# Expert rows added onto the residual by indirect DMAs, with the combine weights inside the gated product

## The diff under test

The combine weights are computed ahead of the lists. The product that makes the lists has a second half of columns, which gives each list row its weight (w_of), and is done in float32 behind the first gate product instead of between its halves. The product of silu and up on VectorE takes that weight as a scalar. The plain gathers and VectorE's adds are replaced by indirect DMAs with an add onto x2: eight over the outputs of the first 15 experts, issued once expert 14's rows are stored, and four over the last expert's rows. Rows that a transfer has nothing for point at a row of zeros. Row indices are computed during the first expert. ScalarE evicts both halves of the last Y, and the split of one tail chunk moves behind the pT evictions.

```diff
-    y_d = nc.dram_tensor("expert_out_scratch", (NE * P, D), F32).ap()
+    LAST_ROWS = (NE - 1) * P
+    y_d = nc.dram_tensor("expert_out_scratch", (LAST_ROWS + 1, D), F32).ap()
+    y_last_d = nc.dram_tensor("last_expert_out_scratch", (P + 1, D), F32).ap()
...
@@ SyncE, end of the experts
-            rows_out(1, NE // 2 - 1)
+            for n in range(2):
+                wait_read(sp, ("Y", 1, n), it=NE // 2 - 1)
+            sp.dma_start(y_last_d[0:P, :], Y[1][:]).then_inc(last_out, 16)
...
@@ GpSimd, before the experts
+            pool.memset(zeros[:], 0.0).then_inc(zeros_set, 1)
+            pool.wait_ge(zeros_set, 1)
+            for t, row in ((y_d, LAST_ROWS), (y_last_d, P), (y_over_d, OVER_ROWS)):
+                pool.dma_start(t[row].rearrange("(a b) -> a b", a=4), zeros[:]).then_inc(zeros_out, 16)
...
@@ GpSimd, behind its last gather of X
+            pool.wait_ge(rows_ready, 1)
+            pool.wait_ge(zeros_out, 48)
+            pool.wait_ge(Y_out[0], 16 * (NE // 2))
+            pool.wait_ge(Y_out[1], 16 * (NE // 2 - 1))
+            for k in range(2):
+                for i in range(T):
+                    if k > 0:
+                        pool.wait_ge(yg_in[i], 16)
+                    pool.indirect_dma_start(x2[:, i, :], None, y_d,
+                                            bass.IndirectOffsetOnAxis(slot_i[:, k, i:i + 1].bitcast(U32), 0),
+                                            compute_op=ALU.add).then_inc(yg_in[i], 16)
+            for i in range(T):
+                pool.wait_ge(yg_in[i], 32)
...
-            for s in range(2):
-                pool.wait_ge(Y_out[s], 16 * (NE // 2))
+            pool.wait_ge(last_out, 16)
             for i in range(T):
-                for k in range(2):
-                    pool.indirect_dma_start(yg[i][k][:], None, y_d,
-                                            bass.IndirectOffsetOnAxis(slot_i[:, k, i:i + 1].bitcast(U32), 0))\
-                        .then_inc(yg_in[i], 16)
+                pool.wait_ge(yg_in[i], 32)
+                pool.indirect_dma_start(x2[:, i, :], None, y_last_d,
+                                        bass.IndirectOffsetOnAxis(last_i[:, i:i + 1].bitcast(U32), 0),
+                                        compute_op=ALU.add).then_inc(yg_in[i], 16)
...
@@ ScalarE, last expert and behind it
                 act.activation(Y[par][:, 0:HALF], b[:], copy).then_inc(free_of(("Y", par, 0)), 1)
+                if last:
+                    b = wait_full(act, ("Y", "last", 1), it=it)
+                    act.activation(Y[par][:, HALF:], b[:], copy).then_inc(free_of(("Y", par, 1)), 1)
...
-            hi_part(C_TAIL + 2)
...
                 act.activation(pT_hi[:, k, :], b[:], copy).then_inc(pT_hi_ready, 1)
+            hi_part(C_TAIL + 2)
...
@@ VectorE
+            for k in range(2):
+                for i in range(T):
+                    dve.tensor_scalar(in_tile[:, k, i, 1, :], iota_f[:, 0:TL], tile_at[:, k, i:i + 1],
+                                      combine_w[:, k, i:i + 1], ALU.is_equal, ALU.mult).then_inc(weight_marks, 1)
             lo_part(C_MOE + 3)
+            b = wait_full(dve, "lists")
+            step(dve.tensor_copy(w_of[:], b[:, TL:2 * TL]))
+            dve.tensor_copy(token_of[:], b[:, 0:TL]).then_inc(free_of("lists"), 1)
...
-                dve.tensor_tensor(he[:], b[:], sil[:], ALU.mult).then_inc(free_of(("U", par)), 1)
+                w_now = w_of[:, 4 * (2 * it + par):4 * (2 * it + par) + 1] if isinstance(it, int) else \
+                    w_of[:, bass.ds(it * 8 + 4 * par, 1)]
+                dve.scalar_tensor_tensor(out=he[:], in0=b[:], scalar=w_now, in1=sil[:],
+                                         op0=ALU.mult, op1=ALU.mult).then_inc(free_of(("U", par)), 1)
...
-            for i in range(T):
-                dve.wait_ge(yg_in[i], 32)
-                step(dve.scalar_tensor_tensor(out=x2[:, i, :], in0=yg[i][0][:], scalar=combine_w[:, 0, i:i + 1],
-                                              in1=x2[:, i, :], op0=ALU.mult, op1=ALU.add))
-                dve.scalar_tensor_tensor(out=x2[:, i, :], in0=yg[i][1][:], scalar=combine_w[:, 1, i:i + 1],
-                                         in1=x2[:, i, :], op0=ALU.mult, op1=ALU.add).then_inc(x3_ready, 1)
...
@@ TensorE
-                        ins = pe.matmul(b[:, 0:TL], in_row[:, k, i, :], in_tile[:, k, i, :], start=(n == 1),
+                        pe.wait_ge(weight_marks, n)
+                        ins = pe.matmul(b[:, 0:2 * TL], in_row[:, k, i, :],
+                                        in_tile[:, k, i].rearrange("p a t -> p (a t)"), start=(n == 1),
                                         stop=(n == 2 * T))
...
-            up_or_gate(("G", "first"), C_MOE, 0, 0, between=all_lists)
+            up_or_gate(("G", "first"), C_MOE, 0, 0)
+            all_lists()
...
             for i in range(T):
-                pe.wait_ge(x3_ready, i + 1)
+                pe.wait_ge(yg_in[i], 48)
```

## What the kernel has to compute

```python
# h: (512, 1024); top-1 group of 4, then top-2 of its 4 experts: every token has 2 of 16 experts
combine = onehot(group) * within_group_softmax * gate_group      # (512, 16), two nonzeros a row
y = 0
for e in range(16):
    he = silu(h @ w_gate[e]) * (h @ w_up[e])                      # 1024 -> 512
    y = y + combine[:, e:e + 1] * (he @ w_down[e])                # 512 -> 1024
x = x + y
gate = sigmoid(rms_norm(x, norm_ple) @ w_ple_gate)                # the tail
x = x + gate * (p @ w_ple_proj)
return rms_norm(x, norm_final)
```

## Baseline

| | us |
|---|---|
| median of three runs | 767.25 |
| lowest, highest | 766.26, 768.66 |
| the profiled execution, its time | 766.23 |
| its span | 764.5 |
| busy in it: PE, DVE, ACT, POOL | 714.8, 531.8, 417.8, 93.9 |
| last store of expert rows issued | 687.00 |
| last add onto the residual starts | 706.63 |

### Profiler output for the unedited kernel

One profiled execution on the slowest core, in us unless ns is written; L12 is line 12 of the kernel. 1 busy time (PEld: TensorE's weight loads), 2 busy tenths in 40 slices (PEclk: granted clock), 3 DMA queues, 4 the chain that ended last, 5 costly groups with the idle time before them and its releaser, 6 DMA issues.

```text
span 764.5 us, 9665 instructions
## 1 busy us (share of the span) xinstructions
PE 714.8 (93%) x3423; PEld 599.2 (78%) x3423; DVE 531.8 (70%) x593; ACT 417.8 (55%) x454; POOL 93.9 (12%) x128
## 2 busy tenths in 40 slices
PE   3999999999999999999569999999999999978994
PEld 3888888888888888888458888888888888856783
DVE  4849486453365525844569999999999999966625
ACT  6482933452344342133237787777877778852713
POOL 2040411110011123000041100000000000004101
PEclk9999999999999999999669999999999999988998
DMA  8831314223122375243547999999999999787002
GB/s 241 272 112 56 111 56 143 92 97 110 56 82 97 125 270 169 96 181 141 190 133 307 379 408 408 415 408 418 418 416 414 417 410 415 319 307 266 5 1 110
DMA packets 57170, 173.33 MB, mean 227 GB/s; under 512 B 8080, under 2 KB 27056, under 8 KB 44720
## 3 DMA queue, kind: packets, MB, share of 16 engines
q1 hardware_dynamic: 47856, 146.67, 50.3%
q10 hardware_dynamic: 5824, 13.63, 4.8%
q0 software_dynamic: 3456, 12.58, 4.6%
HBM read 156.10 MB, written 16.78 MB: 226 GB/s over the span
## 4 chain that ended last, share of the span: by engine, by line
PE 82%; DVE 6%; DMA 4%; ACT 3%; issue 3%; POOL 1%; SPq 0%; POOLq 0%; DVEq 0%; ACTq 0%
PE bank L1629 25%; PE bank L1631 25%; PE bank L1630 25%; PE bank L1857 2%; DMA raw<-in_w_in_dram 1%; PE bank L1738 1%; PE bank L1891 1%; ACT whi L878 1%; PE bank L1726 1%; DVE wlo L1188 1%; DMA yg<-expert_out_scratch,slot_i 1%; PE bank L1782 1%; DMA h_scratch<-h 1%; PE bank L1728 1%; PE bank L1727 1%
## 5 line engine op out<-in xcount | busy, mean ns | idle before, releaser
L1188 DVE TENSOR_TENSOR wlo<-raw,whi 128x2048 fp32r<-128x2048 f32 x127 | 290.4, 2296 | 65.1 <-ACT whi L878 56.8
L878 ACT ACTIVATE whi<-raw 128x2048 fp32r<-128x2048 f32 x127 | 244.4, 1924 | 80.4 <-PE bank L1631 73.4
L1629 PE MATMUL bank<-hT_hi,whi 128*128 128x512 f32 x256 | 103.2, 403 | 4.1 <-DVE hT_lo L1212 4.1
L1629 PE MATMUL bank<-whi,XT_hi 128*128 128x512 f32 x256 | 103.9, 406 | 1.7 <-DVE XT_lo L1485 1.5
L1630 PE MATMUL bank<-hT_lo,whi 128*128 128x512 f32 x256 | 101.5, 396 | 0.0
L1631 PE MATMUL bank<-hT_hi,wlo 128*128 128x512 f32 x256 | 101.4, 396 | 0.0
L1631 PE MATMUL bank<-whi,XT_lo 128*128 128x512 f32 x256 | 101.0, 395 | 0.0
L1630 PE MATMUL bank<-wlo,XT_hi 128*128 128x512 f32 x256 | 100.9, 394 | 0.0
L1629 PEld LDWEIGHTS bank<-hT_hi,whi 128*128 128x128 f32 x256 | 49.3, 192 | 15.2 <-issue 4.5
L1629 PEld LDWEIGHTS bank<-whi,XT_hi 128*128 128x128 f32 x256 | 48.9, 191 | 11.5 <-DVE XT_lo L1485 1.9
L1631 PEld LDWEIGHTS bank<-hT_hi,wlo 128*128 128x128 f32 x256 | 49.1, 192 | 10.6
(11 more groups left out here) (261 smaller groups left out, 1245.0 us busy)
## 6 DMA issues: line engine op xcount, KB each, us to landing
raw<-in_w_exp_gate_dram SPq DMA_DIRECT2D x32, 1024.0 KB, 10.6
raw<-in_w_exp_up_dram SPq DMA_DIRECT2D x32, 1024.0 KB, 9.1
raw<-in_w_exp_down_dram SPq DMA_DIRECT2D x32, 1024.0 KB, 9.9
raw<-in_w_in_dram SPq DMA_DIRECT2D x18, 1024.0 KB, 5.3
expert_out_scratch<-Y SPq DMA_DIRECT2D x16, 512.0 KB, 5.9
gates_scratch<-stage ACTq DMA_DIRECT2D x16, 256.0 KB, 2.0
raw<-in_w_out_dram SPq DMA_DIRECT2D x4, 1024.0 KB, 5.1
raw<-in_w_ple_gate_dram SPq DMA_DIRECT2D x4, 1024.0 KB, 11.4
```

The source lines that it names most:

```text
L878: act.activation(whi[c % SPLIT_SLOTS][:], raw[raw_slot[c]][:], copy).then_inc(hi_ready, 1)
L1188: dve.tensor_tensor(wlo[c % SPLIT_SLOTS][:], raw[raw_slot[c]][:], whi[c % SPLIT_SLOTS][:].bitcast(F32), ALU.subtract).then_inc(lo_ready, 1)
L1629: pe.matmul(dst, lhs[0], rhs[0], start=first, stop=False)
```

## Measured

The edit cost 2.9% of the run time.

The changed kernel takes 788.19 us (median of 6 runs, 787.3 to 790.75), the kernel before 766.75 us beside it (6 runs, 764.53 to 768.66): a ratio of 1.0286, 95% interval 1.027 to 1.0302. It is 21.4 us slower, and outside the stated range of 757.5 to 775. The profiled execution of the changed kernel took 787.73 us, with a span of 785.9 us; the spans of the two profiled executions differ by 21.4 us too.

The account below looks back on a forecast made before the run. TensorE sets the pace through the experts; behind them, the last store and transfers onto x2 bound it, with the projection of p ending near there. Sum: 767.2 - 6 (end) + 1.3 (lists) = 762.5 us, range 757.5 to 775.

Parts of the forecast that it names:

- four adds behind the last store end near 701 us: Behind the experts: four issues from 690.4, 1.24 us apart, end near 695.4; the last lands near 701, against 707.9.
- the projection of p starts 4 us sooner and ends near 700 us: TensorE behind the experts: moving a weight chunk's split behind the pT evictions ends this second path near 700; about 6 us.
- the prediction's own sum: Whole kernel: 767.2 before, minus 6 behind the experts, plus 1.3 for the lists, gives 762.5 us.
- The rival: DMA behind the experts: adding transfers take twice the engine time; eight end near 704, four near 714; about 774 us; slower 0.32.
- The lists were charged 1 to 1.5 us: Ahead of the experts: a full fp32 product of twice the columns takes 1 to 1.5 us more than 0.98 us.

## Looking back

### Why the prediction was wrong

**Main cause.** An indirect DMA that adds costs the DMA engines here twice what the same DMA costs as a copy, and the change makes twelve of them where there were eight copies. In the changed kernel twelve adding transfers held the 16 engines for 32.2 us (40.3% of an 80 us window); with the same twelve transfers copying it was 16.3 us, and the kernel took 775.4 us instead of 788.2. So 12.8 of the 21.4 us lost are the add itself (the runs with copies lie between 771.8 and 776.8, so this is good to some 4 us). Without the eight early adds the kernel took 767.9 us, the time of before.

This agrees with a rule of the Trainium skill, DMA: Bandwidth & Descriptors, section Rules for kernel authors: "The accumulate reads its destination and writes it later". By that, each byte moved costs a read of the destination besides the copy; the traces agree, with twice the engine time for the same bytes (32.2 against 16.3 us). That this read is where the time goes, no run shows by itself.

**The step that failed: four adds behind the last store end near 701 us.** It priced them by the issue and landing of plain gathers, 1.24 us apart and 5 to 6.2 us to land, and took for granted that they could start at 690.4. They started at 714.65, and the last one's rows were in at 729.2. Three terms were wrong. The store ahead of them took 24.6 us instead of 2.6, because it stood in SyncE's queue behind 5 MB of tail weights, and these shared the engines with eight adds: the engines were full from 676 to 713. The issues were 1.85 us apart. And the landing took up to 9.0 us, with little but these four adds running.

**A second step failed: the projection of p starts 4 us sooner and ends near 700 us, for a gain of about 6.** Its first product before was read at 692.6 us, but starts at 690.80, 3.8 us behind the last block of Y. Without the eight early adds, where nothing but the projection held the end, it started 2.5 us behind that block, its last copy 15.3 us instead of 17.65, and the stretch from that block to the evicted transposes of x2 shrank by 2.7 us (21.4 to 18.7). By the prediction's own sum a gain of 2.7 us gives 765.8 us and not 762.5, even with adds that cost nothing. That run took 767.9 us.

**The rival had the mechanism and a size too small.** The prediction named the doubled engine time as the way to a slower kernel, with the eight adds ending near 704, the last four near 714 and a time of 774 us. The doubling was right (2.7 against 1.36 us a transfer), the ends were not: the eight ended at 709 to 711 in the two runs whose chains show it, and x2 was complete at 729. What it left out: the last four could not follow the eight closely. Their store lay among that work, they were issued only when it had landed (714.4), and the engines then began again from idle, so another 15 us went by until x2 was complete. It should have had most of the chance, since the prediction had the engines at 90% in the very stretch into which the adds were moved.

**Not enough by itself.** With the last store issued from ScalarE's queue it landed in 8.5 us instead of 24.6, and the kernel took 788.3 us, the same: the eighth early add landed at 711 and took over as the limit. The Trainium skill, DMA: Bandwidth & Descriptors, section Queues, rings and completion order, says that an engine goes round-robin between the queues it has work for; the 8.5 us agree, for a queue with nothing ahead of it. With two of the tail loads put behind the store it landed in 7.8 us and the kernel took 788.0 us, again by the eighth add, which landed at 709.1: those loads still ran beside the adds. With all twelve adds behind the last store, clear of the weights, it took 798.2 us and the adds held the engines for 33.6 us, so it is not the weights that make them slow. Nor are the rows of zeros: four copies of mostly such rows took 1.43 us of the engines each, the gathers of before 1.45.

**The small terms.** The lists were charged 1 to 1.5 us. Their matmuls did take 1.95 us instead of 0.98, but from VectorE's first operation on the list positions, at 383.24 us before and 385.64 after, to the first gated product, at 408.41 and 409.83, the time fell by 1 us; the mean granted clock from 350 to 400 us was 0.80 instead of 0.73, with the step from 1.2 to 2.4 GHz inside the first gate product in both traces: 2.7 us into it (393.14 to 395.84) against 6.0 us (390.87 to 396.89), behind a wait of TensorE of 1.53 us in both. That this paid for the lists fits, but was not tried by itself. What was not charged at all were the 15 small VectorE operations for the row indices, 3 us behind the first expert's step: with them moved into a wait ahead of the lists the kernel took 785.0 us, 3.2 us less, and TensorE's wait of 2.3 us for a split of the weights (wlo) was gone.

**What is left.** The add and the row indices are 12.8 + 3.2 = 16.0 of 21.4 us, if they add up. With copies in place of adds, the trace has 4.7 us left behind the last block of Y. The store landed 12.9 us after its issue instead of 2.6, 10.3 us more, and what follows it, four transfers and no adds on VectorE in place of eight gathers and eight adds, gave 5.6 us back (13.2 us from the landed store to the first evicted transposes of x2, against 18.8). So the rest lies in the store, which even copies hold up when they run beside the tail weights. How much of those 10.3 us is its place in SyncE's queue and how much the eight copies, no run separates.

### What to carry to other kernels

A DMA that adds onto its destination is to be priced in engine time, and here that was twice a copy's, to save eight VectorE operations of 1.28 us. Before work is moved under another stage, look at the DMA row of that stage: at 90% busy, transfers put in delay the ones that count: here it was the small store at the end, on which the next step hangs, that paid. And ask what the second-longest path would allow: here the projection left 2.7 us to gain, whatever the adds cost. Zero rows that make every transfer whole keep the code simple, but here they were moved and paid like any other row.

### What the runs showed that was not expected

GpSimd's issue of an adding indirect DMA took 1.54 us against 0.94 us for a copying one, and some took 2.2 to 3.5 us. A 0.5 MB store took 2.6, 7.8, 8.5, 12.9 or 24.6 us, by what stood beside and ahead of it. And where all twelve adds ran behind the last store, the landing that ended the eight adds was followed by 2.3 us before GpSimd issued again (722.84 to 725.11), in which it passed the branch over the unused further path.
